# Rows of seven experts stored by choice in DRAM and added once, in place of scatter products

## The diff under test

The finished rows of the first seven experts are not scattered by products. ScalarE and VectorE copy one half each to a buffer YR, and GpSimd stores the 128 rows with one indirect transfer to a DRAM tensor `choices` of 512 rows: row t holds the row of token t's first choice, row 256 + t that of its second. The list of rows of each expert is made in the first expert: VectorE works out for each token and choice its slot and expert (`places`), four indirect transfers write the token numbers into a DRAM table `by_slot`, and the table is read back as `lists`. Empty slots hold 4096, which the bounds check leaves out. Both tensors are set beforehand, in layer 1's attention. In the last step of the last expert `choices` is loaded once (1 MB), and four operations on 128 x 1024 add its rows with the gates of first and second choice to N. The rows of the last expert (and of extra passes) are scattered by products as before, and `turn_ones` runs for the last pair alone.

```diff
+        YR = over("YR", [P, D], F32, "RAW", small_at + 2 * FE + PAIR * TB * P)
+        CHOICES = over("CHOICES", [P, 2 * TB, D], F32, "VN")
...
+        by_slot = nc.dram_tensor("by_slot", [P * 2 * N_EXPERTS, 1], U32, kind="Internal")
+        choices = nc.dram_tensor("choices", [2 * SEQ, D], F32, kind="Internal")
...
@@ SP: the last expert's weights, choices_back before its last step @@
+            def choices_back():
+                for c in "ab":
+                    after(sp, lo1[c], N_EXPERTS * STEPS)
+                sp.wait_ge(y_stored, 16 * LISTED)
+                sp.dma_start(CHOICES[:], choices.ap().rearrange("(j p) n -> p j n", p=P)).then_inc(choices_in, 16)
...
@@ GpSimd @@
+            def blank_choices():
+                pool.dma_start(by_slot.ap().rearrange("(s c) o -> s (c o)", s=P), lists[:]).then_inc(lists_blank, 16)
+                rows = choices.ap().rearrange("(p r) (c n) -> p (r c) n", p=P - CHUNK, n=2 * P)
...
+                for i in range(4):
+                    pool.dma_start(rows[:, 8 * i:8 * (i + 1), :], zeros).then_inc(choices_blank, 16)
+
+            def list_tokens():
...
+                for j in range(2 * TB):
+                    pool.indirect_dma_start(by_slot.ap(), bass.IndirectOffsetOnAxis(ap=places[:, j:j + 1], axis=0),
+                                            tokens[:, j:j + 1], None).then_inc(list_out, 16)
+                pool.wait_ge(list_out, 16 * 2 * TB)
+                pool.dma_start(lists[:], by_slot.ap().rearrange("(s c) o -> s (c o)", s=P)).then_inc(list_in, 16)
+                pool.wait_ge(list_in, 16)
+
+            def store_rows(e):
+                pool.wait_ge(y_out, 2 * (e + 1))
+                pool.indirect_dma_start(choices.ap(), bass.IndirectOffsetOnAxis(ap=lists[:, e:e + 1], axis=0),
+                                        YR[:], None, bounds_check=2 * SEQ - 1, oob_is_err=False).then_inc(y_stored, 16)
...
                 if layer > 0:
                     second_keys(layer)
+                    blank_choices()
...
+                    if (layer, i) == (DEPTH - 1, 2):
+                        pool.wait_ge(choices_blank, 64)
+                        list_tokens()
+                        for e in range(LISTED):
+                            store_rows(e)
...
@@ TensorE, expert: n is the expert, x its place in the pair @@
                     up("a", 0, k, x)
                     turn_hidden(k - 1)
                     up("b", 0, k, x)
-                    if earlier:
-                        scatter(n - 1, *before, 0)
-                        scatter(n - 1, *before, 1)
                     up("a", 1, k, x)
                     up("b", 1, k, x)
-                    if earlier:
-                        scatter(n - 1, *before, 2)
-                        scatter(n - 1, *before, 3)
...
-                    if x == 0:
-                        turn_ones(n, earlier)
+                    if turned:
+                        turn_ones()
...
@@ ScalarE @@
-                    if rows_of is not None:
-                        act.wait_ge(scatter_ready, rows_of * 4 + 2)
-                        take_half(rows_of, 1)
...
+                def take_rows(n):
+
+                    after(act, w2_used["b"], n * STEPS + STEPS)
+                    act.wait_ge(y_stored, n * 16)
+                    a.activation(YR[:, 0:HALF], PS[:, 0, :], ACT.Copy).then_inc(y_out, 1)
...
                     period(k0, earlier)
                     if earlier:
-                        take_half(n - 1, 0)
-                    period(k0 + 1, rows_of=n - 1 if earlier else None)
+                        take_rows(n - 1)
+                    period(k0 + 1)
...
@@ VectorE @@
+                    o.link(v.tensor_scalar(spot[:], rank[:], float(P), None, ALU.is_ge))
...
+                    v.tensor_copy(places[:], spot_sums[:]).then_inc(places_done, 1)
...
+                def add_choices():
+
+                    dve.wait_ge(choices_in, 16)
+                    for choice in range(2):
+                        dve.wait_ge(choices_added, choice * TB)
+                        for b in range(TB):
+                            v.scalar_tensor_tensor(out=N[:, b, :], in0=CHOICES[:, choice * TB + b, :],
+                                                   scalar=gw[:, b, 2 + choice:3 + choice], in1=N[:, b, :],
+                                                   op0=ALU.mult, op1=ALU.add).then_inc(choices_added, 1)
+                    dve.wait_ge(choices_added, 2 * TB)
...
-                    if added is not None:
-                        add_rows(*added, 0)
-                        take_half(added[1], 1)
-                        add_rows(*added, 1)
                     if ahead:
                         split1("a", k + 1)
                         split1("b", k + 1)
+                    if between:
+                        between()
                     hidden(k)
-                    if added is not None:
-                        add_rows(*added, 2)
-                        add_rows(*added, 3)
...
+                def take_rows(n):
+
+                    after(dve, w2_used["b"], n * STEPS + STEPS)
+                    dve.wait_ge(y_stored, n * 16)
+                    v.tensor_copy(YR[:, HALF:D], PS[:, 1, :]).then_inc(y_out, 1)
```

More of the change, by code:

```diff
@@ L24 @@
 I32 = mybir.dt.int32
+U32 = mybir.dt.uint32
 ALU = mybir.AluOpType
@@ L459, in hybrid_encoder @@
         rank = sb("rank", [P, TB, N_EXPERTS])
+        spot = sb("spot", [P, TB, N_EXPERTS])
+        spots = sb("spots", [P, TB, N_EXPERTS])
+        spot_sums = sb("spot_sums", [P, 2 * TB])
+        places = sb("places", [P, 2 * TB], U32)
+        tokens = sb("tokens", [P, 2 * TB], U32)
+        lists = sb("lists", [P, 2 * N_EXPERTS], U32)
         cand = sb("cand", [1, N_EXPERTS])
@@ L572, in hybrid_encoder @@
         scatter_done = sem("scatter_done")
+        choices_blank = sem("choices_blank")
+        lists_blank = sem("lists_blank")
+        places_done = sem("places_done")
+        list_out = sem("list_out")
+        list_in = sem("list_in")
+        y_out = sem("y_out")
+        y_stored = sem("y_stored")
+        choices_in = sem("choices_in")
+        choices_added = sem("choices_added")
         scratch = nc.dram_tensor("rel_tail", [DEPTH * H_B, 2 * P], F32, kind="Internal")
+        by_slot = nc.dram_tensor("by_slot", [P * 2 * N_EXPERTS, 1], U32, kind="Internal")
+        choices = nc.dram_tensor("choices", [2 * SEQ, D], F32, kind="Internal")
+        NOBODY = 4096
         rel_rows = rel_bias.rearrange("l h r -> (l h) r")
@@ L578, in hybrid_encoder, with y_parts @@
         block = ctx.enter_context(nc.Block())
-        def y_parts(half, last_step):
-            if last_step and half == 1:
+        def y_parts(half):
+            if half == 1:
                 return S3H["a"][:, 0:HALF], S3L["a"][:, 0:HALF]
@@ L586, in hybrid_encoder, with scatter_bank @@
         GATHER_BANKS = (2, 3, 5, 7)
[L587 to L591, removed]
+        SCATTER_BANKS = (3, 5, 7, 2)
+        LISTED = N_EXPERTS - 1
+        def scatter_bank(i):
+            return PS[:, SCATTER_BANKS[i], :]
         def full_experts(eng):
@@ L752, in up_weights, with expert_weights @@
                     load3(c, e, n * STEPS + j, j)
-            def expert_weights(e, n, ahead):
+            def expert_weights(e, n, ahead, between=None):
                 k0 = n * STEPS
@@ L769, in expert_weights @@
                 step(STEPS - 2, (e + 1, 0) if ahead else None)
+                if between:
+                    between()
                 step(STEPS - 1, (e + 1, 1) if ahead else None)
+            def choices_back():
[3 more added lines that the diff above has]
+                sp.dma_start(CHOICES[:], choices.ap().rearrange("(j p) n -> p j n", p=P)).then_inc(choices_in, 16)
             def extra_weights(e, n):
+                sp.wait_ge(choices_added, 2 * TB)
                 up_weights(e, n, 0)
@@ L782, in _ @@
                 expert_weights(e, e, True)
-            expert_weights(N_EXPERTS - 1, N_EXPERTS - 1, False)
+            expert_weights(N_EXPERTS - 1, N_EXPERTS - 1, False, choices_back)
             after(sp, w2_used["a"], N_EXPERTS * STEPS - 1)
@@ L826, in _ @@
                                    pattern=[[1, P]], channel_multiplier=-1))
+            o.link(g.iota(tokens[:], pattern=[[P, 2 * TB]], base=0, channel_multiplier=1))
+            o.link(g.memset(lists[:], NOBODY))
             g.memset(top8[:], 0.0).then_inc(pool_done, 1)
@@ L1397, in turn_hidden, with last_down @@
                     last.then_inc(turned_ready, 1)
-                def last_down(k, n, m, x):
+                def last_down(k, n, x):
                     after(pe, turned_done, k + 1)
@@ L1410, in last_down @@
                                 if half == 1 and c == "b" and f == 1:
-                                    scatter(n, m, x, 0, True)
-                                    scatter(n, m, x, 1, True)
+                                    scatter(n, x, 0)
```

(132 more changed lines are left out.)

4 lines of the change are left out of this document (3 added, 1 removed).

## What the kernel has to compute

```python
def _swiglu(h, w1, w3, w2):
    return (jax.nn.silu(h @ w1) * (h @ w3)) @ w2

def _moe(h, router, w1, w3, w2):
    t = h.reshape(-1, d)
    top_val, top_idx = lax.top_k((t @ router).astype(jnp.float32), 2)
    gates = jax.nn.softmax(top_val, axis=-1)
    gate_full = jnp.sum(jax.nn.one_hot(top_idx, 8) * gates[..., None], axis=1)
    out = jnp.zeros_like(t)
    for e in range(8):
        out = out + gate_full[:, e:e + 1] * _swiglu(t, w1[e], w3[e], w2[e])   # D_FF_E = 3584
```

## The kernel as it stood

| | before |
|---|---|
| time, median of 3 | 1704.47 us |
| profiled execution: time, span | 1703.94 us, 1702.2 us |
| busy: PE, PEld, DVE, ACT, POOL | 98%, 85%, 79%, 61%, 3% |
| granted TensorE clock, mean | 0.996 |
| chain that ended last | PE 94%, DVE 3%, ACT 1%, DMA 1%, issue 1% |
| read from HBM, written | 468.60 MB, 1.06 MB |
| idle time of PE from 715 to 1690 us, by the view of waits | 2.7 us |

### One profiled run, no edit

The page is one execution under the profiler, slowest core; times in us unless marked ns, Lnnn a source line. Parts: engine busy times, 40 slices in busy tenths (PEclk is TensorE's granted clock), DMA queues, the critical chain, the costliest instruction groups (busy, mean ns, idle before and its releaser), DMA issues.

```text
span 1702.2 us, 24043 instructions
## 1 busy us (share of the span) xinstructions
PE 1670.9 (98%) x9228; PEld 1442.0 (85%) x9228; DVE 1352.2 (79%) x1176; ACT 1046.3 (61%) x935; POOL 49.4 (3%) x71
## 2 busy tenths in 40 slices
PE   8999999999999999999999999999999999999997
PEld 8998988888899898788888888888888888888885
DVE  6866557555688675899898898898888998988986
ACT  5553435444455444577777777777677777777672
POOL 3000000000020000000000000000000000000000
PEclk9999999999999999999999999999999999999998
DMA  8644445655465254399999899999899999999992
GB/s 260 190 149 133 165 152 195 196 181 189 155 213 169 96 182 142 133 395 394 393 379 381 330 361 374 350 373 378 313 388 365 346 386 338 345 387 370 333 384 101
DMA packets 242797, 470.83 MB, mean 277 GB/s; under 512 B 9682, under 2 KB 85556, under 8 KB 242724
## 3 DMA queue, kind: packets, MB, share of 16 engines
q1 hardware_dynamic: 240676, 463.08, 76.3%
q0 software_dynamic: 2048, 6.74, 1.3%
HBM read 468.60 MB, written 1.06 MB: 276 GB/s over the span
## 4 chain that ended last, share of the span: by engine, by line
PE 94%; DVE 3%; ACT 1%; DMA 1%; issue 1%; DVEq 0%; ACTq 0%
PE PS L891 14%; PE PS L892 14%; PE PS L893 14%; PE PS L1384 12%; PE PS L1385 12%; PE PS L1389 12%; PE PS L1298 5%; PE PS L882 3%; PE PS L1300 2%; PE PS L1369 1%; PE PS L1215 1%; PE PS L1444 1%; PE PS L1162 1%; DMA RAW<-in_w_in_dram 1%; DVE SPL L1954 1%; PE PS L1203 1%
## 5 line engine op out<-in xcount | busy, mean ns | idle before, releaser
L1954 DVE TENSOR_TENSOR SPL<-RAW,SPH 128x2048 fp32r<-128x2048 f32 (+2 forms) x106 | 233.8, 2210 | 129.5 <-ACT SPH L1617 129.2
L1384 PE MATMUL PS<-SPH,XGH 128*128 128x512 f32 x672 | 267.0, 397 | 1.0 <-issue 1.0
L1385 PE MATMUL PS<-SPL,XGH 128*128 128x512 f32 x672 | 262.2, 390 | 0.0
L1617 ACT ACTIVATE SPH<-RAW 128x2048 fp32r<-128x2048 f32 (+2 forms) x106 | 195.8, 1850 | 82.4 <-PE PS L893 77.8
L1389 PE MATMUL PS<-SPH,XGL 128*128 128x512 f32 x672 | 180.1, 390 | 0.0
L1389 PEld LDWEIGHTS PS<-SPH,XGL 128*128 128x128 f32 x672 | 126.1, 188 | 26.7
L1384 PEld LDWEIGHTS PS<-SPH,XGH 128*128 128x128 f32 x672 | 126.3, 188 | 25.8 <-issue 1.2
L1385 PEld LDWEIGHTS PS<-SPL,XGH 128*128 128x128 f32 x672 | 126.4, 188 | 24.7
L1954 DVE TENSOR_TENSOR SPL<-R1a_flat,SPH 128x2048 fp32r<-128x2048 f32 x56 | 128.1, 2288 | 20.3 <-ACT SPH L1617 20.3
L1954 DVE TENSOR_TENSOR SPL<-R1b_flat,SPH 128x2048 fp32r<-128x2048 f32 x56 | 128.3, 2291 | 17.0 <-ACT SPH L1617 16.2
L891 PE MATMUL PS<-XT,SPH 128*128 128x256 f32 x464 | 132.0, 285 | 3.5 <-DVE SPL L1954 3.3
(11 more groups left out here) (302 smaller groups left out, 3834.7 us busy)
## 6 DMA issues: line engine op xcount, KB each, us to landing
R1a_flat<-in_moe_w_dram SPq DMA_DIRECT2D x56, 1024.0 KB, 7.2
R1b_flat<-in_moe_w_dram SPq DMA_DIRECT2D x56, 1024.0 KB, 7.4
R3a_flat<-in_moe_w_dram SPq DMA_DIRECT2D x56, 1024.0 KB, 7.1
R3b<-in_moe_w_dram SPq DMA_DIRECT2D x56, 1024.0 KB, 7.6
R2a<-in_moe_w_dram SPq DMA_DIRECT2D x56, 1024.0 KB, 7.5
R2b<-in_moe_w_dram SPq DMA_DIRECT2D x56, 1024.0 KB, 7.6
RAW<-in_ffn_w_dram SPq DMA_DIRECT2D x33, 1024.0 KB, 5.3
RAW<-in_w_in_dram SPq DMA_DIRECT2D x28, 1024.0 KB, 5.4
```

Of the source, the lines that this page charges most:

```text
L1384: mm(dst, XGH[:, t, s], WH[:, i, :], start=(t == 0), stop=False)
L1385: mm(dst, XGH[:, t, s], WL[:, i, :], start=False, stop=False)
L1617: return a.activation(dst, src, ACT.Copy)
L1954: return v.tensor_tensor(dst, src, hi, ALU.subtract)
```

## Forecast, written ahead of the run

TensorE, busy all the time from 737 us on in the stage of experts, was taken as the bound. 1704.5 - 12.7 (products) - 1.3 (turns) + 0.8 (allowances) = 1691.3 us; predicted 1691.0 us, range 1687.5 to 1697.0.

## Measured

Faster: a run takes 0.56% less time than it did.

With the change the kernel takes 1694.80 us (median of 4 runs, 1693.28 to 1696.06) against 1704.32 us before (1704.01 to 1704.53): 9.5 us less, a ratio of 0.9944 with a 95% interval of 0.9927 to 0.9961. The profiled execution took 1696.06 us.

What follows compares the result with a forecast made beforehand.

Steps and rivals of the forecast that it cites:

- 12.7 us for the products: Stage of experts, TensorE: 56 scatter products, seven experts with eight each, about 0.227 us apart, go; they take 12.7 us.
- 1.3 us for the turns: Stage of experts, TensorE: 12 of 16 turns of one-hot rows go, an estimated 1.3 us at their start distance.
- the relief of VectorE: VectorE loses 28 additions of 743 ns, each vector engine one copy an expert; off the path, gives only slack.
- have time: First expert's lists, built by small VectorE operations, and the stores of 0.5 MB an expert: an expert lasts over 100 us.
- 0.5 us was allowed for the load back and the four additions: Last step, before the last hidden product, where VectorE has no later splits: 0.5 us allowed for the additions.
- 0.3 us was allowed for the blanking in layer 1: Layer 1: the blanking shares transfers with weight loads; another 0.3 us allowed.
- these 0.8 us: The amount added in the forecast's sum, from allowances of 0.5 us for the additions and 0.3 us for the blanking.
- full transfer engines: Stage of experts: if full at about 362 GB/s, stores and load back add 13 us, about 1717 us; slower by over 0.2%: 0.08.

## Afterwards

### Why the prediction was right, and 3.8 us too low

The main cause of the faster time: TensorE was busy almost without a gap in the stage of the experts (2.7 us idle from 715 to 1690 us), and the change takes 56 scatter products and 12 turns of one-hot rows out of it. With 56 spare products of the same size put back, and all else of the change kept, the kernel took 1707.11 us in place of 1694.80. In the traces each step that had held eight such products went from 18.69 to 16.89 us. The seven steps and the turns gave back 13.5 us. Against them stands one loss that was not forecast, 3.8 us in one step of the first expert.

- The gain was forecast as 12.7 us for the products and 1.3 us for the turns. For the products that holds: seven steps gave 1.80 us each, 12.6 us. The turns of a pair gave 0.44 us each in the two places where they can be read apart; those of the first expert went into the wait told below. With VectorE's list operations moved to a later step the kernel took 1690.68 us, 14.1 us under the 1704.76 us of before. That this meets the forecast 14.0 us to 0.1 us is chance: the runs of the two kernels spread by 1.7 and 2.6 us, and their profiled executions lie 12.9 us apart.
- That the relief of VectorE is worth nothing by itself was right too. The kernel with spare products had all of that relief and was not faster than before.
- That the list and the stores "have time" because an expert lasts over 100 us is the step that failed, for the list. The stores do have time (6.3 us to land). The list is late for nobody, but the nine operations that make it were put into VectorE's second step, and there they hold up what TensorE wants next: 1.75 us on VectorE, and a wait of 2.3 us on TensorE for the low part of the turned hidden rows (HTL). The forecast asked when the result is needed, not what stands behind the operations on VectorE, and put them at nothing. The trace of before shows that there was no room: in the second and the third step of the first expert HTL was done 0.15 us before the product that takes it up, as short as behind the wait of 2.3 us. In the fourth step it was 2.0 us before it, and about 0.9 us more in each further one, up to 4.8 us in the seventh. HTL and that product, in the third and in the seventh step, from the trace of before:

```profile
754.12 0.68 DVE L1954 TENSOR_TENSOR HTL<-PS,HTH 128x512 fp32r<-128x512 f32 x1
754.96 0.47 PE L891 MATMUL PS<-S2ah,HTH 128*128 128x512 f32 x1
...
817.10 0.68 DVE L1954 TENSOR_TENSOR HTL<-PS,HTH 128x512 fp32r<-128x512 f32 x1
822.58 0.39 PE L891 MATMUL PS<-S2ah,HTH 128*128 128x512 f32 x1
```

- With the nine operations moved to before the last step of that expert, the step of the wait took 17.68 us in place of 21.00: 3.3 of the 3.8 us are theirs. With the nine operations alone added to the kernel before, TensorE waited 1.4 us for the same tile and that step became 1.3 us longer (1706.34 us against 1704.76, a difference whose interval just touches none). The traces put the other 0.45 us on the four turns that are gone in the first expert: without them TensorE comes to the same wait earlier, and VectorE does not. With the operations moved the step ahead took 16.97 us in place of 17.53, and the two steps together 34.65 us in place of 34.76.
- The granted clock was not in the forecast. Behind the 2.3 us wait it was 0.66 from 760 to 764 us, and products of 512 columns began 0.43 us apart, not 0.23, which is the lower of the two levels, 1.2 of 2.4 GHz. With idle products in that wait the clock stayed at 1.00 and the step took 19.37 us in place of 21.00. So of the 3.8 us about 1.6 are clock and 2.1 are wait. The Trainium skill, in "TensorE: Matmul & The Clock Gate", section "Wait — 56ns, not 53.3ns?", gives 426.7 ns from start to start for 512 columns at the lower level; the trace's 0.43 us agrees. Its 215.7 ns for the higher level is a little under the 0.227 us that these products show at a clock of 1.00.
- 0.5 us was allowed for the load back and the four additions in the last step. They cost nothing: the last two intervals between turns take 16.89 and 11.44 us in both kernels. The additions end at 1666.5 us, and VectorE's next operation, which makes the last hidden tile, starts at 1668.11, after an idle 1.62 us:

```profile
1661.50 4.99 DVE L2571 SCALAR_TENSOR_TENSOR N<-CHOICES,gw,N 128x1024 f32<-128x1024 f32 x4
1668.11 0.69 DVE L2549 TENSOR_TENSOR small<-small,PS 128x512 f32<-128x512 f32 x1 [1.62 <-issue]
```

- 0.3 us was allowed for the blanking in layer 1. It cost nothing that the traces show: the kernel after runs 0.74 us behind at 30 us, long before the blanking at 484 us, and is 0.74 us behind still at 697 us. That these 0.8 us were not needed hid part of the loss, so it is chance that the forecast of 1691.0 us is too low by just the 3.8 us of that step. The stated range held because it was wide, not because it had this loss in it.
- The way to a slower time that was named, full transfer engines, did not come: steps of 16.89 us hold with 6.3 MB of weights each and with the stores among them, and moving the list operations brought the time back with every transfer still made. It had been worked out with 4.7 MB; with the load back of 2 MB it is 5.8 MB, and at the same 362 GB/s an estimated 16 us in place of 13.

Of the profiled execution 1.8 us more are missing: 0.74 us in the first 30 us, and 1.1 us behind 697 us, where the router's products ran at a granted clock of 0.66 from 700 to 704 us (0.76 before). That part is not shown to be the change's: the kernel with spare products, the same as the change up to there, reached the first expert's turn at 728.03 us, earlier than the kernel before (728.28) and 2.1 us earlier than the change's own profile (730.12), and the kernel before with only the nine operations added, the same as before up to there, reached it at 729.82. It varies from one execution to the next, and what sets it is open. The times spread as much: by 2.8 us over the 4 runs after, and by 2.6 us over the 19 runs of the kernel before beside the experiments.

### What to carry to other kernels

Work taken out of an engine that has no gap is worth what its start distances add up to; for the 56 products here the sum held within 0.1 us. Small helpers for a transfer must be placed by the engine's order at that moment, not by when their result is due: a share of 90% busy says nothing on the first steps, where HTL was done only 0.15 us before it was taken up. Before placing them, read how long the next results of that engine lie ready before they are used, and choose a step where that is longer than the helpers take. Here moving nine small operations by four steps, to where 4.8 us lay between, made the kernel 4.1 us faster, 3.3 us of it in the one step that they had held up.

### What the runs showed of the hardware

A short wait of TensorE can cost more than its length: 2.3 us idle were followed by 3.0 us in which products began 0.43 us apart, at a granted clock of 0.50, and the step lost 3.8 us, 1.6 us of them to the clock. In the execution with spare products a wait of 1.9 us was followed by a granted clock of 0.65 in the next 4 us; with the operations alone in the kernel before, a wait of 1.4 us was followed by 1.00. These are single executions, so they bound nothing.

The nine dependent operations of 128x16 values on VectorE took 0.17 us each but began about 0.21 us apart; operations of 128x2 right behind them took as long and began 0.20 us apart, so the chain costs by its number and not by its 16 columns. The Trainium skill, in "VectorE: DVE Perf Modes", section "Rules for kernel authors", advises for chained operations to keep their number down and not to mind the semaphores; the trace agrees on the number, and no run here leaves the semaphores out.

An indirect store of 128 rows of 4 KB took GpSimd 0.98 us to issue and 6.3 us to land, in a stage whose transfer engines were busy all the time, and no step became longer by it.
